# An attention and projection pipeline on eight cores: the scores of the next unit are issued ahead of the transposes of a former unit's probabilities

### Which function is being tuned?

```python
# SEQ 2048, D 1024, 8 + 8 heads of 64, D_FF 2816, float32
h = rms_norm(x, g_norm_mix) * (1.0 + scale_a) + shift_a      # shift, scale, gate: silu(c) @ w_ada + b_ada
proj = h @ w_in
qa, ka, va, qb, kb, vb, f_logit = split(proj)
log_f = log_sigmoid(f_logit + b_forget)
ya = swa_sink_attention(qa, ka, va, sinks, slopes)           # own chunk of 64 and the one before
yb = forgetting_attention(qb, kb, vb, log_f)                 # causal over all keys, logit bias from cumsum(log_f)
y = concatenate([rms_norm(ya, g_grp_a), rms_norm(yb, g_grp_b)])
x = x + gate_a * (y @ w_out)
h = rms_norm(x, g_norm_ffn) * (1.0 + scale_f) + shift_f
g, u = split(h @ w_gate_up)
x = x + gate_f * ((silu(g) * u) @ w_down)
return rms_norm(x, g_final)
```

### What does the change do?

In each tick the scores of the unit that begins there are put in the list ahead of the transposes of a former unit. Only TensorE reads `S` and `T`; the other engines' orders (`split`, `logits`, `exp`) are untouched.

```diff
@@ Plan.__init__
             out += [("yt", at_[k]) for at_ in [self.yt_at] if k in at_]
+            out += [("S", u) for u in range(self.NU) if at[u] == k]
             out += [("T", q) for q in t_at.get(k, [])]
-            out += [("S", u) for u in range(self.NU) if at[u] == k]
             if k < len(self.dense):
                 out.append(("job", k))
             out += [("P", q) for q in p_at.get(k, [])]
```

### What did one profiled run look like?

One profiled execution on the slowest core, in us unless ns is written; L12 is line 12 of the kernel. 1 busy time (PEld: TensorE's weight loads), 2 busy tenths in 40 slices (PEclk: granted clock), 3 DMA queues, 4 the chain that ended last, 5 costly groups with the idle time before them and its releaser, 6 DMA issues. The chain is left out here.

```text
span 668.7 us, 10143 instructions; the slowest of 8 cores (652.4 to 668.7 us)
## 1 busy us (share of the span) xinstructions
PE 587.5 (88%) x3717; PEld 531.5 (79%) x3717; DVE 406.8 (61%) x840; ACT 323.9 (48%) x608; POOL 244.0 (36%) x173
## 2 busy tenths in 40 slices
PE   3187966999699999999987999598899999999995
PEld 2187966888598888988976888476899999987884
DVE  0676268853577679666856446757546666564434
ACT  3133467786685456646435335554543343444311
POOL 1154432085598975857375444208000000000000
PEclk9687767999799999999998999889899999999998
DMA  8994866638738587625452253087656765468101
GB/s 221 295 307 142 243 222 209 233 126 269 245 113 302 199 296 219 201 85 175 128 189 95 80 172 146 0 270 235 196 180 190 252 220 189 158 221 312 64 1 63
DMA packets 50183, 124.79 MB, mean 187 GB/s; under 512 B 3870, under 2 KB 23766, under 8 KB 48982
## 3 DMA queue, kind: packets, MB, share of 16 engines
q1 hardware_dynamic: 50134, 124.15, 56.0%
HBM read 123.02 MB, written 1.11 MB: 186 GB/s over the span
## 5 line engine op out<-in xcount | busy, mean ns | idle before, releaser
L735 POOL TENSOR_TENSOR w_lo<-w_raw,w_hi 128x512 fp32r<-128x512 f32 (+1 forms) x64 | 87.7, 1395 | 120.5 <-ACT w_hi L1057 120.5
L1945 DVE TENSOR_TENSOR o_lo<-o_raw,o_hi 128x3072 fp32r<-128x3072 f32 (+2 forms) x22 | 67.4, 3065 | 36.0 <-ACT o_hi L1849 36.0
L85 PE MATMUL o_bank<-o_hi,in_t_hi 128*128 128x384 f32 (+1 forms) x256 | 85.0, 332 | 4.6 <-DVE in_t_lo L1990 4.6
L87 PE MATMUL o_bank<-o_hi,in_t_lo 128*128 128x384 f32 (+1 forms) x256 | 83.1, 325 | 0.0
L86 PE MATMUL o_bank<-o_lo,in_t_hi 128*128 128x384 f32 (+1 forms) x256 | 82.9, 324 | 0.0
L85 PE MATMUL p_acc<-w_hi,h_halves 128*128 128x264 f32 (+1 forms) x256 | 77.0, 301 | 4.5 <-issue 4.1
L1849 ACT ACTIVATE o_hi<-o_raw 128x3072 fp32r<-128x3072 f32 (+2 forms) x24 | 61.3, 2557 | 27.7 <-PE o_bank L87 24.4
L87 PE MATMUL p_acc<-w_hi,h_halves 128*128 128x264 f32 (+1 forms) x256 | 74.0, 289 | 0.0
L86 PE MATMUL p_acc<-w_lo,h_halves 128*128 128x264 f32 (+1 forms) x256 | 73.8, 288 | 0.0
L85 PE MATMUL p_acc<-h_halves,w_hi 128*128 128x512 f32 (+1 forms) x184 | 65.9, 358 | 0.3 <-DVE y L1415 0.3
L86 PE MATMUL p_acc<-h_halves,w_hi 128*128 128x512 f32 (+1 forms) x184 | 62.6, 340 | 0.0
(11 more groups left out here) (237 smaller groups left out, 1434.9 us busy)
## 6 DMA issues: line engine op xcount, KB each, us to landing
o_raw<-in_w_gate_up SPq DMA_DIRECT2D x12, 1536.0 KB, 8.3
w_raw<-in_w_pan SPq DMA_DIRECT2D x24, 512.0 KB, 4.0
bias<-nf_rows SPq DMA_DIRECT2D x24, 512.0 KB, 6.8
tokens<-in_w_ada SPq DMA_DIRECT2D x24, 512.0 KB, 5.8
o_raw<-in_w_down SPq DMA_DIRECT2D x7, 1536.0 KB, 7.6
x_half<-in_x_half SPq DMA_DIRECT2D x9, 1024.0 KB, 7.0
ada<-in_w_ada SPq DMA_DIRECT2D x16, 512.0 KB, 14.2
tokens<-in_x_tok SPq DMA_DIRECT2D x15, 512.0 KB, 6.3
```

The lines of the kernel that those rows point to most:

```text
L85: nc.tensor.matmul(out, a_hi, b_hi, start=first, stop=False)
L87: return nc.tensor.matmul(out, a_lo, b_hi, start=False, stop=last)
L735: last = nc.gpsimd.tensor_tensor(w_lo[:, slot, rows, 0:w], raw_part(n)[:, rows, :], f32(w_hi[:, slot, rows, 0:w]), ALU.subtract)
L1945: nc.vector.tensor_sub(lo, whole, f32(hi)).then_inc(w_lo, 1)
```

### How long did it take before?

| | |
|---|---|
| time, median of 3 runs | 670.11 us (667.51 to 670.7) |
| the profiled execution | 670.49 us, span 668.7 us on the slowest core |
| spans of the eight cores | 652.4 to 668.7 us |
| TensorE matmuls, busy | 587.5 us, 88% of the span |
| VectorE, ScalarE, GpSimd, busy | 406.8, 323.9, 244.0 us |
| attention units on TensorE | from about 90 to 430 us |

### Did it help?

Change in run time: +1.6%.

The changed kernel took 679.83 us (median of 4 runs, 677.34 to 682.67), against 670.4 us for the kernel before (median of 4). The ratio is 1.0157, with a 95% interval of 1.0092 to 1.0221; it compares the means of the fast executions, which leaves out one of 686.49 us of the kernel before. The changed kernel is slower, by 0.9% to 2.2%. The profiled execution took 681.24 us, its span on the slowest core 679.5 us (668.7 before); the eight cores lie between 659.9 and 679.5 us (652.4 to 668.7 before).

A forecast was written before the change was run, and what follows sets the result against it. The prediction took TensorE to set the pace where the change acts. Its sum was 670.1 - 0.5 + 0.5, about 670.1 us, so it forecast no change, with a range of 666.8 to 673.8 us.

The forecast's parts named there:

- the two blocks that trade places: On TensorE in shared ticks: four transposes last 0.61 us and six scores 0.96 us, in either order.
- next to nothing to gain: On TensorE only a wait can be removed; transposes wait for exponentials only twice, 2.9 us in all.
- The gain of 0 to 1 us: At the swapped pair with the 1.06 us wait at 420.62, scores fill the gap: worth 0 to 1 us.
- the 0.5 us put against the later transposes: In 26 shared ticks transposes, copy and low part come up to 0.96 us later; cost put at 0.5 us.
- The logits' waits for GpSimd's bias: On VectorE, logits often wait for the bias in any case, as in 5.11 us idle before the one at 230.30.
- The rival that the prediction held against itself: VectorE's later low parts delay its sums; TensorE's waits grow 0.96 us in a quarter of 26 ticks: about 676 us; slower 0.15.

The follow-up runs named there:

- run 61: Not a run label but a count: TensorE ran 17 matmuls in the changed kernel where it had run 61 in the kernel before.

### Why was the prediction wrong?

Main cause: in its own order ScalarE has, behind the copy of the transposes, the high part of the next weights. With the scores in front, the transposes and their copy come up to 0.95 us later in each of the 26 shared ticks (those with both), and in the 13 of them that hold a weight panel its high part comes 0.9 us later; GpSimd's low parts, its x_half products and its bias follow without a pause, then VectorE's logits and sums, and TensorE waits. With the weights put in front of the copy on ScalarE, the swap cost nothing: 665.3 us with the swap and 666.64 us without it, ratios to before of 0.9959 and 0.9962 (each to within 0.3%), where the plain swap had 1.0157. And with nothing moved on TensorE, the copy held back on ScalarE by 0.40 to 0.63 us in the same ticks gave 676.59 us (1.0090).

Point by point:

- That the two blocks that trade places cost TensorE the same in either order was right. On core 5 transposes and scores took 1.43 us from their start to the next job's and now take 1.31, while the step from the block ahead of them grew from 0.39 to 0.49 us.
- That there was next to nothing to gain was right: on the slowest core transposes had waited for exponentials 2.9 us in all and now wait 2.0. The gain of 0 to 1 us that was put at the end of the stage did not show; the last three units took 23.5 us instead of 22.2. On core 5 the last transposes and products there ran 1.12 and 1.23 us where they had run 0.66 and 0.74, and the granted clock was at its lower level. The same stretch took 23.1 us with the swap and the weights in front (22.2 and 22.6 without the swap), 22.5 with the weights alone held back, and 23.7 and 23.8 with the copy alone held back. So this 1.3 us comes for the most part from the later copy, and not by way of the weights.
- The step that failed is the 0.5 us put against the later transposes, in a sum that came to 670.1 us; the measured loss is about 10 us. It followed only what uses them, the copy, the low part and the products, and those do have a whole dense job of slack. It did not ask what else stands behind the copy in ScalarE's order. Holding back 13 weight panels alone, by 0.76 us each, lengthened the stretch from the first to the last of the attention units' sums of products (the median of the cores) from 312.7 to 317.5 us and the time to 672.25 us (1.0059).
- The logits' waits for GpSimd's bias, 5.11 us at one place, were read as a cushion: logits that wait anyway can take a delay. They were the path. In one shared tick of core 5 the bias was done 0.79 us later against the pair, and the logits started 0.79 us later.
- The rival that the prediction held against itself, slower at about 676 us because VectorE takes up the later low parts, named the right end of the chain, VectorE's late sums and TensorE's wait for them, but began it with VectorE's late low parts. These stayed late when the weights stood in front, and the loss was gone. It also spread the growth evenly, at 0.96 us for a quarter of the ticks: the typical core lost 5.5 us in the profiled execution, near the rival's 6, but the slowest core had single waits of 4.84 and 2.81 us with the clock at half around them, and the metric is the slowest core. The wait of 4.84 us stood behind one VectorE instruction (`late_sum`) that took 6.78 us beside GpSimd's work, and 0.75 to 1.90 us on most cores. That the rival's 676 us came near the measured 679.83 us is in part luck.

What stays open: of the 5.5 us, 1.3 lie in the local units, where the statistics' transposes waited 1.04 us for VectorE after the change; with the weights in front that part of the swap's cost is still 0.7 us. Together with the 1.3 us of the last three units, 2.6 of the 5.5 us are thus not shown to go by way of the weights. What makes `late_sum` long on some cores was not tried either; with the weights in front and no swap, one core had it at 9.21 us with a wait of 7.20 us behind it, in an execution of 666.64 us, so one such wait alone does not make a slow kernel. And neither hold alone gave the whole of the change's 1.57%: the copy gave 0.90%, held back by two thirds of the swap's delay, and the weights gave 0.59%.

### What carries over to other kernels?

When a step is moved on one engine, look at what stands behind its consumer in the consumer's own order, not only at who needs the result: an in-order engine passes the delay on to work that has nothing to do with the step. The Trainium skill, page "PSUM — Partial Sum Buffer", section "Engine vs sequencer instructions", calls the queues of ScalarE, VectorE and GpSimd strict FIFO; this trace agrees, as the weights' high part started at 233.34 us, only behind the copy at 232.84, while with the weights listed first it started at 227.51 us, ahead of the transposes at 228.52. If engine X waits often for Y, ask whether Y itself starts on a signal that the change delays; idle time before X is no slack if Y has no pause. Work that feeds the longest chain goes in front of work with a whole job to spare: here this gave 0.4% by itself.

### What did the runs show of the hardware?

A delay of 0.87 us on ScalarE came out at the end of 17 us of work on three engines as 0.79 us. On the slowest core of the changed kernel, TensorE's granted clock was 0.52 in the 7 us around the end of a wait of 4.84 us, and 0.99 in the next 7 us; around the end of a wait of 2.81 us it was 0.51, then 1.00. In the first of the two stretches TensorE ran 17 matmuls where it had run 61 before.

A VectorE instruction that takes 0.75 us at its shortest (`late_sum`, 128x1024) took 6.78 us on that core while five GpSimd instructions ran beside it, and ended 0.55 us after the last of them. It took 4.33 to 9.21 us on seven of the 64 profiled cores, beside three to seven GpSimd instructions, and 0.75 to 1.90 us on the others; on 61 of the 64 it ended 0.54 to 0.56 us after one of them had. That GpSimd's instructions hold this one up is what these rows suggest; no run here took the two apart.
